# Fourteen modulation blocks of a two-block transformer move from TensorE to VectorE, inside the convolution layer

## The chip, the cores and the metric

One core of one Trainium2 chip runs the whole program. The metric is device microseconds of one launch, the median of several runs. TensorE (PE; its weight loads are PEld), VectorE (DVE), ScalarE (ACT) and GpSimd (POOL) compute; SyncE (SP) issues the weight transfers. All data are 32-bit floats.

## The reference, cut to what matters

Two transformer blocks run one after the other on 256 tokens of width 1024. Each takes its shifts, scales and gates from a condition vector, by one row-vector product per layer (in the second block, twice: it has two layers):

```
mod   = silu(c)     @ w_ada + b_ada      # for the 256 tokens
mod_c = silu(c_ctx) @ w_ada + b_ada      # for the context, of which only some columns are used
```

The first block ends in a convolution layer, which is where most of the change takes place:

```
val, gate = split(h @ w_up, 2)                 # 1024 -> 2 x 2816
gate = depthwise_conv_3x3(gate) + conv_b       # on a 4 x 64 grid of tokens
x = x + gt2 * ((gelu(gate) * val) @ w_down)    # 2816 -> 1024
```

The second block follows: projections, a grouped-query attention (GQA, 8 heads, 2 blocks of 128 queries: 16 score tiles), a recurrent branch, and then, twice, a layer of 16 experts whose weights (400 MB in all) are streamed.

## The kernel before, in words

**Weights.** Every matrix comes through `ring`, six slots of 2 MB. `weight_items` writes the order of the transfers out by hand. SP sends them in this order; before an item it waits until the item six places earlier has been used (`G.last_user`), and nothing behind a waiting item is sent. VectorE and TensorE wait on `slot_full`.

**Modulation blocks.** The products with the condition vectors are cut into 36 blocks of 1024 x 512 (2 MB each). On TensorE, `mod(i)` multiplies the block by `cond`, in which both conditions stand as two of 32 columns: 8 matmuls of 128x32 weights with 512 columns, in four column strips, into one PSUM bank. ScalarE copies the bank to `mrow`; when the next block's `mod` has been issued, `mod_turn` transposes `mrow` with four 128x128 transposes into another bank, and VectorE's `mod(i)` (L1624, L1628) adds the four strips and the bias into `modc`. Blocks 16 to 21 run in the convolution layer, one after each group of four channel tiles; 22 to 29 are work that `gqa_fill` puts into the even score tiles of the attention; 30 to 35 come later.

**Banks.** `Groups` hands out PSUM banks. The four banks of the first ring go round in the order in which TensorE opens them: `open` waits until the use four openings earlier has been read and given back by `give` on the reading engine. It is a strict order: an opening for any purpose takes the next bank.

**Convolution layer.** 22 channel tiles `j` of 128 channels, in six groups `g` of four (the last of two). For each tile TensorE opens a bank for `("ug", j)` and one for `("uv", j)` and runs 8 matmuls for each (L789). ScalarE copies `ug` into a padded grid (L1429) and `uv` into `ff` (L1252); VectorE reads the grid in nine chained steps (L1890, L1892), `conv_done`; ScalarE applies Gelu (L1441), GpSimd multiplies into `ff`, `ff_ready`. At `j` = 12 the context's normalization `norm(3)` runs beside it on TensorE, ScalarE and VectorE. Then the down projection: 22 tiles of 8 matmuls (L810) into the four banks of the second ring, and the residual sum (L1906).

**Attention.** For each of 16 score tiles `i`: TensorE computes the scores of `i + 2` (L525), runs the fill work, then waits for the probabilities of `i` and transposes them (L463); VectorE takes the maximum (L1741) and scales (L1753), ScalarE takes the exponential (L1344).

Of the kernel before, what the change touches and what calls it, by code (L numbers as in the profile page):

```python
# [9 lines left out]
ALU = mybir.AluOpType  # L10
# [4 lines left out]
KD = D // 128  # L15
# [12 lines left out]
A_H, A_KV, A_D = 8, 2, 64  # L28
# [5 lines left out]
EV_KA, EV_QB, EV_VB, EV_OB, EV_GT = 512, 768, 1792, 2304, 2816  # L34


MLA_FILL = {1: ("gk", 0), 3: ("gk", 1), 5: ("gk", 2), 7: ("gk", 3), 9: ("gv", 0), 11: ("gv", 1), 13: ("gv", 2)}
GQA_FILL = {3: 0, 5: 1, 7: 2, 9: 3}

# [130 lines left out]
def weight_items(w):  # L170

    items = []

    def cols(key, a, c0, n, k=KD):
        items.append((key, [((0, k * n), k, a[0:k * 128, c0:c0 + n].rearrange("(k p) n -> p k n", p=128))]))

    def rows(key, a, r0, k, n=D):
        items.append((key, [((0, k * n), k, a[r0:r0 + k * 128, :].rearrange("(k p) n -> p k n", p=128))]))

    def mod(i):  # L180
        src = w["w_ada"][0] if i < 12 else w["w_mod_2"][0] if i < 24 else w["w_mod_2"][1]
        cols(("mod", i), src, (i % 12) * 512, 512)

    mods = iter(range(36))
    for _ in range(4):
        mod(next(mods))
    w_in = w["w_in"][0]
    cols("kvr", w_in, IN_KV, IN_GQ - IN_KV)
    cols("w_ukv", w["w_ukv"][0], 0, 1024, 2)
    cols("qc", w_in, 0, Q_LORA)  # L190
    cols("w_uq", w["w_uq"][0], 0, MLA_H * QH, 3)
    for j in range(MLA_H):
        mod(next(mods))
        if j == 0:
            cols("gk", w_in, IN_GK, 512)
        if j == 4:
            cols("gv", w_in, IN_GV, 512)
    cols("gq", w_in, IN_GQ, 512)
    for _ in range(2):
        mod(next(mods))  # L200
    cols("low", w_in, IN_LOW, 32)
    cols("gr", w_in, IN_GR, 512)
    for _ in range(2):
        mod(next(mods))
    for g in range(2):
        cols(("gate_mla", g), w_in, IN_GATE + 512 * g, 512)
        cols(("gate_gla", g), w_in, IN_GATE + D + 512 * g, 512)
        if g == 0:
            rows("w_br_mla", w["w_br_mla"][0], 0, 4)
            rows("w_br_gla", w["w_br_gla"][0], 0, 4)  # L210
    for g in range(2):
        rows(("w_out", g), w["w_out"][0], 512 * g, 4)
    for g in range(6):
        n = min(512, D_FF - 512 * g)
        cols(("up_gate", g), w["w_up"][0], D_FF + 512 * g, n)
        cols(("up_val", g), w["w_up"][0], 512 * g, n)
        mod(next(mods))
    for g in range(6):
        rows(("down", g), w["w_down"][0], 512 * g, min(4, KF - 4 * g))
    even = w["w_in_even_2"][0]  # L220
    cols("e_k", even, EV_QB + 512, 512)
    cols("e_kv", even, EV_KA, 256)
    cols("e_gt", even, EV_GT, 16)
    cols("e_qa", even, 0, 512)
    cols("e_ob", even, EV_OB, 512)
    for j in range(A_H):
        mod(next(mods))
        if j == 0:
            cols("e_q", even, EV_QB, 512)
    cols("e_vb", even, EV_VB, 512)  # L230
    for i in mods:
        mod(i)
    for g in range(2):
        rows(("e_out", g), w["w_out_even_2"][0], 512 * g, 4)
    cols(("router", 0), w["w_router_2"][0], 0, N_EXP)
    between = []
    mine, items = items, between
    for g in range(2):
        cols(("o_in", g), w["w_in_odd_2"][0], 512 * g, 512)
    items.append(("pool", [((0, TB * 4 * T), TB, w["pool"].rearrange("b p n -> p b n"))]))  # L240
    groups = w["w_pool_grp_2"][0].rearrange("g c e -> (g c) e")
    cols("w_grp", groups, 0, 256)
    cols(("router", 1), w["w_router_2"][1], 0, N_EXP)
    return mine, between


def build(nc, w, consts, out):
# [3 lines left out]
    with ctx:  # L251
# [13 lines left out]
        modc = sb("modc", [128, 3 * 96])  # L265
        cond = sb("cond", [128, 2, KD, 32])
        mrow = sb("mrow", [128, 512])
        gain = sb("gain", [128, 8 * KD])
        rs = sb("rs", [128, T])
        xT = sb("xT", [128, KD, T])  # L270
# [180 lines left out]
        def _(pe):  # L451
# [22 lines left out]
            def mod(i):  # L474

                x = w3(weights(pe, ("mod", i)), KD, 512)
                b = G.open(pe, ("mod", i))
                for half in range(2):
                    for q in range(4):
                        k = q + 4 * half  # L480
                        ins = pe.matmul(b[32 * q:32 * q + 32, :], cond[:, 0 if i < 12 else 1, k, :], x[:, k, :],  # L481
                                        start=(half == 0), stop=(half == 1), skip_group_check=True)
                G.close(ins, ("mod", i))
                G.over(("mod", i))
                if pending:
                    mod_turn()
                pending.append(i)

            def norm(c, second=False):

# [290 lines left out]
            for g in range(6):  # L781
                xg, xv = (w3(weights(pe, (key, g)), KD, min(512, D_FF - 512 * g)) for key in ("up_gate", "up_val"))
                for j in range(min(4, KF - 4 * g)):
                    for tag, x in (("ug", xg), ("uv", xv)):
                        b = G.open(pe, (tag, 4 * g + j))
                        for k in range(KD):
                            if g + j == 0:
                                normed(2, k + 1)
                            ins = pe.matmul(b[:, 0:T], x[:, k, j * 128:j * 128 + 128], hT[:, k, 0:T],  # L789
                                            start=(k == 0), stop=(k == KD - 1))  # L790
                        G.close(ins, (tag, 4 * g + j))
                    if 4 * g + j == CTX_NORM:
                        norm(3)
                G.over(("up_gate", g), ("up_val", g))
                mod(16 + g)
                if 4 * g + 4 == CTX_NORM:

                    pe.wait_ge(sem("ctx2_in"), 16)
                    for i in range(4):
                        b = G.open(pe, ("ct", i))  # L800
                        turn(("ct", i), b, [xc2[:, tb, k * 128:k * 128 + 128] for k in (2 * i, 2 * i + 1)
                                            for tb in range(TB)])
            mod_turn()
            for g in range(6):
                x = w3(weights(pe, ("down", g)), min(4, KF - 4 * g), D)
                for k in range(min(4, KF - 4 * g)):
                    j = 4 * g + k
                    pe.wait_ge(sem("ff_ready"), j + 1)
                    for n in range(KD):
                        ins = pe.matmul(acc[n // 2][:, (n % 2) * T:(n % 2) * T + T], x[:, k, n * 128:n * 128 + 128],  # L810
# [60 lines left out]
                G.read(pe, ("eqT", hp))  # L871

            def gqa_fill(i):
                if i % 2 == 0:
                    mod(22 + i // 2)
                elif i in GQA_FILL:
                    j = GQA_FILL[i]
                    x = w3(weights(pe, "e_q"), KD, 512)
                    b = G.open(pe, ("eq", j))
# [285 lines left out]

        @block.sync
        def _(sp):
            def send(items, limit):
                for n, (key, pieces) in enumerate(items):
                    sl, _ = place[key]  # L1170
                    if limit + n >= SLOTS:
                        sp.wait_ge(done, G.last_user[sequence[limit + n - SLOTS]])
                    for (lo, hi), k, src in pieces:
                        sp.dma_start(ring[:, sl * SLOT + lo:sl * SLOT + hi].rearrange("p (k n) -> p k n", k=k),
                                     src).then_inc(slot_full[sl], 16)
# [63 lines left out]
        def _(act):  # L1239
# [38 lines left out]
            def mod(i):  # L1278

                b = G.take(act, ("mod", i))  # L1280
                if i:
                    act.wait_ge(done, G.number[("mod_t", i - 1)])
                G.give(act.activation(mrow, b, ACT.Copy), ("mod", i))

            act.wait_ge(sem("eps_ready"), 1)
# [135 lines left out]
            for j in range(KF):  # L1421
# [6 lines left out]
                grid = pad[:, j % 3, :].rearrange("p (r c) -> p r c", r=ROWS + 2)[:, 1:ROWS + 1, 1:GRID_W + 1]  # L1428
                G.give(act.copy(grid, b[:, 0:T].rearrange("p (r c) -> p r c", r=ROWS)), ("ug", j))  # L1429
                evict(("uv", j), ff[:, j, :], n=T)  # L1430
                if j % 4 == 3:
                    mod(16 + j // 4)
                if j == CTX_NORM - 1:
                    for i in range(4):
                        evict(("ct", i), xc2T[:, 2 * i:2 * i + 2, :].rearrange("p a b -> p (a b)"))
# [5 lines left out]
                    act.activation(gel[:, (j - 1) % 3, :], gel[:, (j - 1) % 3, :], ACT.Gelu).then_inc(sem("gelu_done"), 1)  # L1441
                if j == CTX_NORM + 2:
                    shift(3, mc(1, 0, 1), hT[:, :, T:2 * T])
            mod(21)
            act.wait_ge(sem("conv_done"), KF)
            act.activation(gel[:, (KF - 1) % 3, :], gel[:, (KF - 1) % 3, :], ACT.Gelu).then_inc(sem("gelu_done"), 1)
            squares(4, xT, lambda k: act.wait_ge(sem("ff_added"), k + 1))
# [43 lines left out]
                                G.take(act, ("eqT", hp))[0:A_D, :]), ("eqT", hp))  # L1491

            def gqa_fill(i):
                if i % 2 == 0:
                    mod(22 + i // 2)
                elif i in GQA_FILL:
                    to_raw(4 + GQA_FILL[i])

            attend("gqa", A_H, A_D ** -0.5, e_prob, e_probT, gqa_fill)
# [106 lines left out]
        def _(dve):  # L1606
# [12 lines left out]
            def mod(i):  # L1619
# [6 lines left out]
                G.read(dve, ("mod_t", i))  # L1626
                bias = vc("b_ada", jj, 4) if which == 0 else vc("b_mod_2", 48 * (which - 1) + jj, 4)
                link(dve.tensor_tensor(to, to, bias.unsqueeze(2).to_broadcast([128, 4, 2]), ALU.add))  # L1628

            def set_gain(i, scale, g):  # L1630
                link(dve.scalar_tensor_tensor(gains(i), scale, 1.0, g, ALU.add, ALU.mult))
# [249 lines left out]
            for j in range(KF):  # L1881
# [14 lines left out]
                if j == CTX_NORM:  # L1896
                    set_gain(4, mc(1, 1, 1), vc("g_norm1_2", 0, KD))
                    norm(3, xc2T, gains(4), hT[:, :, T:2 * T])
                if j % 4 == 3 and j > 3:
                    mod(16 + j // 4 - 1)  # L1900
            mod(20)
            mod(21)
            gate = mc(0, 5)
            for n in range(KD):
                G.take(dve, ("ff", n // 2))
# [92 lines left out]
                                       G.take(dve, ("eqT", hp))[0:A_D, :]), ("eqT", hp))  # L1998

            def gqa_fill(i):  # L2000
                if i % 2 == 0:
                    if i:
                        mod(22 + i // 2 - 1)
                    if i - 1 in GQA_FILL:
                        convolve(4 + GQA_FILL[i - 1])

            attend("gqa", A_H, A_D ** -0.5, e_prob, e_probT, e_oT, gqa_fill)

# [86 lines left out]
            tops(0)  # L2095
            exponents(2)
            keys(2)
            mod(29)
            states(2)
            mod(30)  # L2100
            dve.wait_ge(sem("out_gates"), 1)
# [205 lines left out]
```

## Time and profile before

| | |
|---|---|
| median of 3 runs | 2071.28 us (2069.85 to 2073.32) |
| the profiled execution, its own time | 2072.82 us |
| its span in the trace | 2071.0 us |
| TensorE busy | 1749.7 us, 84% |
| VectorE busy | 495.1 us, 24% |
| convolution layer, up part | 475.7 to 651.7 us |
| convolution layer, down part | 651.7 to 727.8 us |
| GQA attention | 815 to 893 us |
| expert layers | about 1050 us to the end |

Busy shares are means over stages with different limits, so a stage has to be read by itself: the clock that the core was granted, which engine has no gaps there, and what ended the gaps of the others.

### The profile page before, as it was taken

Reading aid. Unit: us, or ns where it says so; the run is one execution under the profiler, and the core shown is the slowest. Engines: PE = TensorE matmul, PEld = TensorE weight load, DVE = VectorE, ACT = ScalarE, POOL = GpSimd, SP = SyncE. Lnnn points to the kernel's source line nnn. Section 1 sums busy time; section 2 is a strip of 40 time slices with the busy share of each in tenths; the row PEclk is TensorE's granted clock in tenths of the full one; section 3 lists DMA queues with packets and bytes.
Section 4 is the critical chain, followed back from the end, with each engine's and each line's share of the span. In section 5 each row is a group of like instructions: output and inputs, shape, how many; then the busy total and the mean of one; then the engine's idle time right before and its main releaser. Section 6 shows DMA issues by size and latency. Waiting matters only on the chain.

```text
span 2071.0 us, 23321 instructions
## 1 busy us (share of the span) xinstructions
PE 1749.7 (84%) x9446; PEld 1069.0 (52%) x9446; DVE 495.1 (24%) x1200; ACT 424.2 (20%) x746; POOL 17.9 (1%) x26
## 2 busy tenths in 40 slices
PE   6999989999999999996878777877788887777776
PEld 4544357887888886553744323432345443233323
DVE  3233145115663036446230000000024000000002
ACT  4222241002131023222221111111123211111111
POOL 0000000000010000000000000000000000000000
PEclk8999897999999999997879988898997888888888
DMA  9425730244556226265279999999955999999995
GB/s 368 159 81 203 288 122 1 82 163 174 183 192 264 80 75 234 89 237 204 104 302 420 423 425 425 424 422 425 425 203 236 403 422 425 424 426 422 424 424 239
DMA packets 129023, 571.76 MB, mean 276 GB/s; under 512 B 11169, under 2 KB 17441, under 8 KB 88002
## 3 DMA queue, kind: packets, MB, share of 16 engines
q1 hardware_dynamic: 127920, 568.67, 68.7%
q10 hardware_dynamic: 1042, 2.24, 0.3%
q8 instruction: 43, 0.70, 0.1%
q14 instruction: 18, 0.15, 0.0%
HBM read 569.83 MB, written 1.05 MB: 276 GB/s over the span
## 4 chain that ended last, share of the span: by engine, by line
PE 58%; DMA 32%; DVE 5%; ACT 2%; issue 2%; SPq 1%; DVEq 0%; ACTq 0%
DMA ring<-in_w_exp_up_dram 24%; PE bank L455 19%; PE bank L789 7%; DMA ring<-in_w_exp_down_dram 6%; PE bank L1075 6%; PE bank L810 4%; PE bank L463 3%; PE bank L481 3%; PE bank L1091 3%; PE bank L1098 2%; PE bank L1137 1%; PE bank L826 1%; PE bank L496 1%; PE bank L525 1%; DMA ring<-in_w_ada_dram 1%
## 5 line engine op out<-in xcount | busy, mean ns | idle before, releaser
L1075 PE MATMUL bank<-ring,arena 128*32 128x512 f32 x2048 | 289.1, 716 | 69.5 <-DMA ring<-in_w_exp_up_dram 51.4
L1091 PE MATMUL bank<-ring,arena 128*32 128x512 f32 x1024 | 163.9, 781 | 72.2 <-DVE arena L2249 45.5
L1075 PEld LDWEIGHTS bank<-ring,arena 128*32 128x32 f32 x2048 | 69.8, 126 | 256.2 <-issue 172.4
L2249 DVE TENSOR_TENSOR arena<-arena,bank 128x256 f32<-128x256 f32 x32 | 13.5, 421 | 656.2 <-ACT arena L1575 656.2
L455 PE MATMUL bank<-ring,hT 128*128 128x512 f32 (+4 forms) x480 | 161.7, 494 | 6.5 <-issue 4.9
L789 PE MATMUL bank<-hT,ring 128*128 128x256 f32 x704 | 156.2, 384 | 4.2 <-ACT hT L1276 4.2
L789 PEld LDWEIGHTS bank<-hT,ring 128*128 128x128 f32 x704 | 135.4, 193 | 24.1 <-issue 5.4
L1098 PE MATMUL bank<-arena 128*128 (+1 forms) x512 | 122.7, 394 | 29.0 <-DVE arena L2253 29.0
L1098 PEld LDWEIGHTS bank<-arena 128*128 128x128 f32 x512 | 97.4, 195 | 75.0 <-issue 58.9
L455 PEld LDWEIGHTS bank<-ring,hT 128*128 128x128 f32 x480 | 87.3, 193 | 76.6 <-issue 66.9
L1091 PEld LDWEIGHTS bank<-ring,arena 128*32 128x32 f32 x1024 | 34.4, 130 | 176.8 <-issue 90.3
L1061 PEld LDWEIGHTS bank<-arena 128*128 128x128 f32 x960 | 113.3, 194 | 1.5
L1061 PE MATMUL bank<-arena 128*128 x960 | 111.2, 275 | 0.0
L455 PE MATMUL bank<-hT,ring 128*128 128x256 f32 (+1 forms) x464 | 108.1, 391 | 0.0
L455 PE MATMUL bank<-arena,ring 128*128 128x256 f32 x416 | 97.3, 390 | 3.8 <-DVE arena L1858 2.1
L455 PEld LDWEIGHTS bank<-hT,ring 128*128 128x128 f32 (+1 forms) x464 | 87.6, 190 | 22.4 <-issue 10.7
L1252 ACT ACTIVATE arena<-bank 128x256 f32<-128x256 f32 (+2 forms) x82 | 38.2, 470 | 271.7 <-PE bank L455 136.0
L1571 ACT COPY arena<-bank 128x512 f32<-128x512 f32 x32 | 32.8, 1025 | 291.1 <-PE bank L1075 291.0
L1892 DVE SCALAR_TENSOR_TENSOR arena<-arena,vcol 128x256 f32<-128x256 f32 x176 | 90.2, 512 | 6.3
L455 PEld LDWEIGHTS bank<-arena,ring 128*128 128x128 f32 x416 | 81.3, 196 | 16.6 <-issue 3.5
L463 PE MATMUL bank<-cst,arena 128*128 128x128 f32 (+2 forms) x326 | 49.7, 293 | 38.4 <-DVEq L2136 10.2
L481 PE MATMUL bank<-ring,cond 128*32 128x512 f32 x576 | 75.2, 642 | 3.6 <-DMA ring<-in_w_ada_dram 3.6
(304 smaller groups left out, 1609.4 us busy)
## 6 DMA issues: line engine op xcount, KB each, us to landing
ring<-in_w_exp_gate_dram SPq DMA_DIRECT2D x128, 1024.0 KB, 20.3
ring<-in_w_exp_up_dram SPq DMA_DIRECT2D x128, 1024.0 KB, 22.4
ring<-in_w_exp_down_dram SPq DMA_DIRECT2D x64, 2048.0 KB, 22.7
ring<-in_w_mod_dram SPq DMA_DIRECT2D x24, 2048.0 KB, 13.7
ring<-in_w_ada_dram SPq DMA_DIRECT2D x12, 2048.0 KB, 13.2
ring<-in_w_up_dram SPq DMA_DIRECT2D x10, 2048.0 KB, 11.4
ring<-in_w_in_dram SPq DMA_DIRECT2D x8, 2048.0 KB, 14.0
ring<-in_w_down_dram SPq DMA_DIRECT2D x5, 2048.0 KB, 12.5
```

Of the source, the lines that this page charges most:

```text
L455: ins = pe.matmul(b, lhs(k), rhs(k), start=(k == 0), stop=(k == n - 1))
L463: ins = pe.transpose(b[0:m, j * p:j * p + p], src, ident[0:p, 0:p])
L481: ins = pe.matmul(b[32 * q:32 * q + 32, :], cond[:, 0 if i < 12 else 1, k, :], x[:, k, :], start=(half == 0), stop=(half == 1), skip_group ...
L789: ins = pe.matmul(b[:, 0:T], x[:, k, j * 128:j * 128 + 128], hT[:, k, 0:T], start=(k == 0), stop=(k == KD - 1))
L810: ins = pe.matmul(acc[n // 2][:, (n % 2) * T:(n % 2) * T + T], x[:, k, n * 128:n * 128 + 128], ff[:, j, :], start=(j == 0 and n % 2 == 0), ...
L1061: ins = pe.matmul(bank[0][:, k * CAP:(k + 1) * CAP], h_tm[:, tb, k * 128:k * 128 + 128], hot_flat[:, bass.ds(e * CAP + tb * N_EXP * CAP, C ...
L1075: ins = pe.matmul(bank[0][32 * q:32 * q + 32, :], xe[:, k * CAP:(k + 1) * CAP], x[:, o:o + 512], start=(k == 0), stop=(k == KD - 1), skip_ ...
L1091: ins = pe.matmul(bank[2 + h][32 * q:32 * q + 32, :], act_t[:, 4 * j + q, :], x[:, q, h * 512:h * 512 + 512], start=(j == 0), stop=(j == 1 ...
L1098: ins = pe.matmul(acc[n // 2][:, (n % 2) * T:(n % 2) * T + T], dsb[:, n // 4, (n % 4) * 128:(n % 4) * 128 + 128], gates_flat[:, bass.ds(e ...
L1252: G.give(act.activation(to, src, func, **kw), name)
L1571: act.copy(gu.rearrange("p (k c) -> p c k", k=4), bank[0].rearrange("p (c k) -> p c k", k=4)).then_inc(sem("gu_copied"), 1)
L1892: ins = dve.scalar_tensor_tensor(y, win, tap(i, j), y, ALU.mult, ALU.add)
```

## The change

Blocks 16 to 29 (`SUMMED`) have only one condition that is used. For these, VectorE multiplies each of the block's eight rows of 128x512 by the condition's column (one value for each partition) and adds it to `msum` (`mod_sum`: one TENSOR_SCALAR and seven SCALAR_TENSOR_TENSOR of 128x512). What is left, the sum over the 128 partitions, is done by TensorE's new `mod_columns`: four matmuls with 128x128 of `msum` as weights and two columns of ones. VectorE's `mod_columns` adds the bias. ScalarE's copy and the transposes are gone for these blocks.

The places change too. Blocks 16 to 20 are summed two rows for each channel tile, after its convolution, and 21 four rows in tiles 20 and 21; 22 to 29 are summed behind the last convolution, beside the down projection, so that the attention has none. TensorE runs `mod_columns(15 + g)` behind tile `j` = 4g + 1 for g = 1 to 5, and 21 to 29 before the even tiles 2 to 18 of the down projection. VectorE reads the result of 16 to 19 behind tiles 7, 11, 15 and 19. The blocks' transfers move accordingly: 22 to 29 go between the pieces of `w_down`; a slot with such a block is free when its sum is done.

```diff
+SUMMED = list(range(16, 30))
+PE_MODS = [i for i in range(36) if i not in SUMMED]
 (order of transfers)
     for g in range(6):
         rows(("down", g), w["w_down"][0], 512 * g, min(4, KF - 4 * g))
+        for _ in range((1, 2, 2, 2, 1, 0)[g]):
+            mod(next(mods))
...
-    for j in range(A_H):
-        mod(next(mods))
-        if j == 0:
-            cols("e_q", even, EV_QB, 512)
+    cols("e_q", even, EV_QB, 512)
 (TensorE)
+            def mod_columns(i):
+                n = SUMMED.index(i)
+                b = G.open(pe, ("mod_t", i))
+                pe.wait_ge(sem("mod_summed"), n + 1)
+                for c in range(4):
+                    ins = pe.matmul(b[:, 2 * c:2 * c + 2], msum[:, n % 4, c * 128:c * 128 + 128], ones[:, 0:2],
+                                    start=True, stop=True, skip_group_check=True)
+                G.close(ins, ("mod_t", i))
...
                     if 4 * g + j == CTX_NORM:
                         norm(3)
+                    if g and j == 1:
+                        mod_columns(15 + g)
                 G.over(("up_gate", g), ("up_val", g))
-                mod(16 + g)
...
-            mod_turn()
             for g in range(6):
...
                     j = 4 * g + k
+                    if j % 2 == 0 and 2 <= j <= 18:
+                        mod_columns(20 + j // 2)
                     pe.wait_ge(sem("ff_ready"), j + 1)
...
             def gqa_fill(i):
-                if i % 2 == 0:
-                    mod(22 + i // 2)
-                elif i in GQA_FILL:
+                if i in GQA_FILL:
 (SP: a slot with a summed block)
+                    sp.wait_ge(sem("mod_summed"), SUMMED.index(key[1]) + 1)
 (VectorE)
+            def mod_sum(i, lo, hi):
+                n = SUMMED.index(i)
+                a, which = msum[:, n % 4, :], 0 if i < 12 else 1
...
+                if lo == 0:
+                    if n >= 4:
+                        dve.wait_ge(done, G.number[("mod_t", SUMMED[n - 4])])
+                    dve.wait_ge(slot_full[sl], count)
+                for k in range(lo, hi):
+                    if k == 0:
+                        ins = dve.tensor_scalar(a, x[:, 0, :], cond[:, which, 0, 0:1], None, ALU.mult)
+                    else:
+                        ins = dve.scalar_tensor_tensor(a, x[:, k, :], cond[:, which, k, 0:1], a, ALU.mult, ALU.add)
+                    if k < KD - 1:
+                        link(ins)
+                if hi == KD:
+                    ins.then_inc(sem("mod_summed"), 1)
+            def mod_columns(i):
...
+                b = G.take(dve, ("mod_t", i))
...
+                G.give(dve.tensor_tensor(to, b[:, 0:8].rearrange("p (j r) -> p j r", r=2)[:, :, 0], bias, ALU.add),
+                       ("mod_t", i))
 (VectorE, in the loop over tiles j, behind the nine steps)
-                if j % 4 == 3 and j > 3:
-                    mod(16 + j // 4 - 1)
-            mod(20)
-            mod(21)
+                if j < 20:
+                    mod_sum(16 + j // 4, 2 * (j % 4), 2 * (j % 4) + 2)
+                    if j % 4 == 3 and j > 3:
+                        mod_columns(15 + j // 4)
+                else:
+                    mod_sum(21, 4 * (j - 20), 4 * (j - 20) + 4)
+            mod_columns(20)
+            for i in range(22, 30):
+                mod_sum(i, 0, KD)
+                mod_columns(i - 1)
+            mod_columns(29)
```

A smaller scratch area for dynamic transfers (1024 bytes) makes room for `msum`; no transfer of this kernel is issued by GpSimd.

## Rows read from the trace of the kernel before

**Rows 1.** Windows: stage, busy us of each engine, granted clock, DMA share, GB/s.
```profile
475.70:651.70 176.00, 175.15 (x857) 145.13 (x858) 108.58 (x224) 41.55 (x103) 17.19 (x22) 0.98 0.53 194
651.70:731.00 79.30, 79.30 (x370) 69.73 (x368) 3.58 (x10) 4.38 (x9) 0.49 (x1) 1.00 0.44 158
815.00:898.40 83.40, 76.95 (x422) 40.51 (x423) 38.53 (x117) 24.09 (x54) 0.00 (x0) 0.92 0.50 183
1050.00:2071.00 1021.00, 787.68 (x5014) 388.57 (x5014) 89.75 (x169) 187.56 (x258) 0.00 (x0) 0.86 0.94 389
```

**Rows 2.** Timeline, TensorE, convolution layer: start, us, instruction, [idle before].
```profile
475.71 30.80 PE L789 MATMUL bank<-hT,ring 128*128 128x256 f32 x128 [4.20 <-ACT hT L1276]
...
508.30 27.89 PE L789 MATMUL bank<-hT,ring 128*128 128x256 f32 x128
...
537.97 0.66 PE L463 MATMUL bank<-cst,mrow 128*128 128x128 f32 x4
538.47 27.79 PE L789 MATMUL bank<-hT,ring 128*128 128x256 f32 x128
...
647.88 1.92 PE L481 MATMUL bank<-ring,cond 128*32 128x512 f32 x16
...
651.69 76.14 PE L810 MATMUL bank<-arena,ring 128*128 128x256 f32 x352
```

**Rows 3.** Timeline, one channel tile: ScalarE's copy, then VectorE's nine steps.
```profile
518.96 0.38 ACT L1429 COPY arena<-bank 128x256 f32<-128x256 f32 x1 [2.77 <-PE bank L789]
519.37 0.41 DVE L1890 TENSOR_SCALAR arena<-arena,vcol 128x256 f32<-128x256 f32 x1 [1.98 <-ACT arena L1429]
519.82 4.47 DVE L1892 SCALAR_TENSOR_TENSOR arena<-arena,vcol 128x256 f32<-128x256 f32 x8
```

**Rows 4.** Timeline, VectorE, the same operations at 128x512, linked one to the next.
```profile
773.10 0.49 DVE L1931 TENSOR_SCALAR arena<-arena,vcol 128x512 f32<-128x512 f32 x1 [13.06 <-ACT arena L1467]
773.62 0.75 DVE L1932 SCALAR_TENSOR_TENSOR arena<-arena,vcol 128x512 f32<-128x512 f32 x1
774.41 0.75 DVE L1933 SCALAR_TENSOR_TENSOR arena<-arena,vcol 128x512 f32<-128x512 f32 x1
```

**Rows 5.** Timeline, TensorE, small matmuls with 128x128 weights (first and last of 12).
```profile
893.75 0.39 PE L891 MATMUL bank<-arena,cst 128*128 128x4 f32 x2
...
896.23 0.37 PE L893 MATMUL bank<-arena,cst 128*128 128x8 f32 x2
```

**Rows 6.** Windows behind an idle stretch of TensorE (columns as in rows 1).
```profile
475.70:477.70 2.00, 1.99 (x5) 1.65 (x6) 2.00 (x6) 2.00 (x6) 0.00 (x0) 0.50 1.05 385
...
482.00:489.00 7.00, 7.00 (x34) 6.17 (x33) 4.29 (x9) 0.76 (x2) 0.00 (x0) 1.00 0.55 201
```

**Rows 7.** Timeline, TensorE, the attention's transposes with a block, without, at low clock.
```profile
820.28 0.63 PE L463 MATMUL bank<-cst,arena 128*128 128x128 f32 x4 [0.36 <-DVE arena L1753]
...
823.16 1.08 PE L463 MATMUL bank<-cst,arena 128*128 128x128 f32 x4 [1.20 <-DVE arena L1753]
...
826.18 3.64 PE L481 MATMUL bank<-ring,cond 128*32 128x512 f32 x16
...
830.25 0.60 PE L463 MATMUL bank<-cst,arena 128*128 128x128 f32 x4
...
835.39 0.60 PE L463 MATMUL bank<-cst,arena 128*128 128x128 f32 x4
...
866.66 0.60 PE L463 MATMUL bank<-cst,arena 128*128 128x128 f32 x4
...
870.59 0.60 PE L463 MATMUL bank<-cst,arena 128*128 128x128 f32 x4
...
873.44 0.63 PE L463 MATMUL bank<-cst,arena 128*128 128x128 f32 x4 [1.20 <-DVE arena L1753]
...
890.48 0.63 PE L463 MATMUL bank<-cst,arena 128*128 128x128 f32 x4 [1.47 <-DVE arena L1753]
```

**Rows 8.** DMA issues: KB each, us from issue to landing.
```profile
ring<-in_w_mod_dram SPq DMA_DIRECT2D x24, 2048.0 KB, 13.7
```

More of the change, by code:

```diff
@@ L267, in build @@
         mrow = sb("mrow", [128, 512])
+        msum = sb("msum", [128, 4, 512])
         gain = sb("gain", [128, 8 * KD])
@@ L1167, in _, with free @@
         def _(sp):
+            def free(key):
+                if key[0] == "mod" and key[1] in SUMMED:
+                    sp.wait_ge(sem("mod_summed"), SUMMED.index(key[1]) + 1)
+                else:
+                    sp.wait_ge(done, G.last_user[key])
             def send(items, limit):
@@ L1171, in send @@
                     if limit + n >= SLOTS:
-                        sp.wait_ge(done, G.last_user[sequence[limit + n - SLOTS]])
+                        free(sequence[limit + n - SLOTS])
                     for (lo, hi), k, src in pieces:
@@ L1281, in mod @@
                 if i:
-                    act.wait_ge(done, G.number[("mod_t", i - 1)])
+                    act.wait_ge(done, G.number[("mod_t", PE_MODS[PE_MODS.index(i) - 1])])
                 G.give(act.activation(mrow, b, ACT.Copy), ("mod", i))
@@ L1430, in _ @@
                 evict(("uv", j), ff[:, j, :], n=T)
-                if j % 4 == 3:
-                    mod(16 + j // 4)
                 if j == CTX_NORM - 1:
@@ L1493, in gqa_fill @@
             def gqa_fill(i):
-                if i % 2 == 0:
-                    mod(22 + i // 2)
-                elif i in GQA_FILL:
+                if i in GQA_FILL:
                     to_raw(4 + GQA_FILL[i])
@@ L1628, in mod @@
                 link(dve.tensor_tensor(to, to, bias.unsqueeze(2).to_broadcast([128, 4, 2]), ALU.add))
+            def mod_sum(i, lo, hi):
+                n = SUMMED.index(i)
+                a, which = msum[:, n % 4, :], 0 if i < 12 else 1
+                sl, count = place[("mod", i)]
+                x = w3(ring[:, sl * SLOT:(sl + 1) * SLOT], KD, 512)
+                if lo == 0:
[12 more added lines that the diff above has]
+            def mod_columns(i):
+                which, jj = i // 12, (i % 12) * 4
+                to = modc[:, 96 * which + 2 * jj:96 * which + 2 * jj + 8].rearrange("p (j r) -> p j r", r=2)[:, :, 0]
+                b = G.take(dve, ("mod_t", i))
+                bias = vc("b_ada", jj, 4) if which == 0 else vc("b_mod_2", 48 * (which - 1) + jj, 4)
+                G.give(dve.tensor_tensor(to, b[:, 0:8].rearrange("p (j r) -> p j r", r=2)[:, :, 0], bias, ALU.add),
+                       ("mod_t", i))
             def set_gain(i, scale, g):
@@ L1898, in _ @@
                     norm(3, xc2T, gains(4), hT[:, :, T:2 * T])
-                if j % 4 == 3 and j > 3:
-                    mod(16 + j // 4 - 1)
-            mod(20)
-            mod(21)
+                if j < 20:
+                    mod_sum(16 + j // 4, 2 * (j % 4), 2 * (j % 4) + 2)
+                    if j % 4 == 3 and j > 3:
+                        mod_columns(15 + j // 4)
+                else:
+                    mod_sum(21, 4 * (j - 20), 4 * (j - 20) + 4)
[4 more added lines that the diff above has]
+            mod_columns(29)
+            for i in range(16, 30):
+                G.read(dve, ("mod_t", i))
             gate = mc(0, 5)
@@ L2000, in gqa_fill @@
             def gqa_fill(i):
[L2001 to L2005, printed above, removed]
+                if i % 2 == 0 and i - 1 in GQA_FILL:
+                    convolve(4 + GQA_FILL[i - 1])
             attend("gqa", A_H, A_D ** -0.5, e_prob, e_probT, e_oT, gqa_fill)
@@ L2097, in _ @@
             keys(2)
-            mod(29)
             states(2)
@@ L2292 @@
     from concourse.bass_utils import run_bass_kernel_spmd as _run
-    nc = _bacc.Bacc("TRN2", target_bir_lowering=False, num_devices=1)
+    nc = _bacc.Bacc("TRN2", target_bir_lowering=False, num_devices=1, dynamic_dma_scratch_size=1024)
     arrays, w = {}, {}
```

## The prediction

> **What bounds the kernel now.** I read the windows by stage first. In the up part of the convolution layer TensorE is busy for 175.15 of 176.00 us at a granted clock of 0.98, in the down part for all of 79.30 us; VectorE is busy for 108.58 us in the one and for 3.58 in the other [rows 1]. So TensorE sets the pace of the layer, and a microsecond taken from it there is a microsecond of the kernel as long as nothing makes it wait instead. The attention is different: TensorE is busy for 76.95 of 83.40 us, but at 0.92 of its clock and partly with fill work [rows 1]. From 1050 us on the expert weights come at 389 GB/s with the DMA engines 94% busy [rows 1]; the ring holds only six slots, and its last items before the experts keep their order, so I take the rest of the kernel to move by what the earlier stages gain or lose.
>
> The second view is the timeline of TensorE. Four channel tiles (128 records) take 27.8 us, 6.9 each, 3.45 for `ug` and 3.45 for `uv`; between the stretches stand the blocks [rows 2]. The third is the timeline of one tile on ScalarE and VectorE: the copy starts at 518.96, the nine steps end at 519.82 + 4.47 = 524.29, so 5.3 us from `ug` to a finished tile, after a wait of 1.98 us for the copy [rows 3]: VectorE has 2.0 us free for each tile.
>
> **What is removed on TensorE in the up part.** The gaps between the stretches are what the blocks cost there: 506.5 to 508.3 is 1.8 us, 536.2 to 538.5 is 2.3 (three more are like it), 647.9 to 651.7 is 3.8, with the last transposes waiting for `mrow` [rows 2]. 1.8 + 4 x 2.3 + 3.8 = 15 us: **-15**.
>
> **What TensorE gets instead.** Four matmuls with 128x128 weights and two columns. The nearest rows are twelve such matmuls with 4 to 8 columns, from 893.75 to 896.23 + 0.37: about 0.22 us each [rows 5]. So 0.9 us for a block: 5 in the up part, **+4.5**, and 9 in the down part, **+8**. Below that the cost can't lie by more than the load that may hide behind a running matmul (0.1 each, 14 x 0.4 = 6 us); above it I see nothing.
>
> **What VectorE gets.** The operation on 128x512 with a column of factors is in the trace: TENSOR_SCALAR 0.49, SCALAR_TENSOR_TENSOR 0.75, and linked ones start 0.79 after each other [rows 4]. Two rows of a block cost 1.6 us, a whole block 0.52 + 7 x 0.79 = 6.05. The Trainium skill ("VectorE: DVE Perf Modes", on the fixed latency of TRN2) gives (N + 151) / 0.96 ns for a 32-bit operation on two tensors, 691 ns at 512; by it, an estimate, a block would be 0.52 + 7 x 0.73 = 5.6 us. The row says 751, and the row goes into the sum; neither changes which engine ends last.
>
> In the up part a tile on VectorE is then 4.9 + 1.6 = 6.5 us against 6.9 on TensorE [rows 3, 4]: it still fits, with 0.4 to spare. At tile 12 VectorE also has the context's normalization and falls behind by some 3 us, which it has not made up by tile 15.
>
> **The wait that comes in.** This decides. The first ring has four banks, taken in turn. From group 1 on TensorE opens a bank for `mod_columns(15 + g)` behind tile 4g + 1. The next openings are `ug` and `uv` of 4g + 2, `ug` of 4g + 3, and the fourth, `uv` of 4g + 3, is the same bank again. VectorE gives it back only behind tile 4g + 3: behind that tile's nine steps and two rows of a sum. And these steps need the `ug` of the same tile, which TensorE has only just finished. So TensorE stands before `uv(4g + 3)` from the end of `ug(4g + 3)` until VectorE is through: 0.1 to the copy, 5.3 to the end of the nine steps [rows 3], 1.6 for the two rows [rows 4], about 0.2 for the bias and 0.15 back to TensorE: 7.3 us when the steps meet no GpSimd product (4.13 instead of 4.47) a little less. In the order before there was no such loop, since the transposes were opened behind `uv(4g + 3)` and read behind the same tile. Queued behind the waiting matmuls on TensorE are all later tiles; ScalarE's eviction of `uv` and the Gelu wait with them, and SP's next weights. It happens for g = 1, 2, 3 and 4 (block 20's bank is only needed again in the down part): three times about 7.2, and at g = 3, where VectorE is late from the normalization, about 9. Together **+31**. Lower bound 4 x 6.9 = 28, with VectorE always free; upper 36, if its lag also stands at g = 4.
>
> A stall of this length costs more than itself. Behind the 4.20 us in which TensorE was idle before the layer, its granted clock was 0.50 (1.2 of 2.4 GHz) from 475.7 to 477.7 and 1.00 from 482 on [rows 6]; the first stretch took 30.80 us where the others take 27.8 [rows 2]: 3.0 lost. Four stalls of 7 us and more: **+12**; below it nothing, if the clock stays up. The Trainium skill ("TensorE: Matmul & The Clock Gate", on oscillation) says that a matmul loop which idles in every round meets a throttled clock in every round; the rows agree for the one stall that they show in this layer, and by that rule all four would pay.
>
> Up part: -15 + 4.5 + 31 + 12 = **+32.5**.
>
> **The down part.** VectorE, idle there before [rows 1], has eight blocks to sum, 6.05 + 0.2 each. TensorE asks for one every two tiles, 2 x 3.45 + 0.9 = 7.8 us (76.14 / 22 = 3.46 for a tile, [rows 2]). VectorE starts about 6 us late, behind tile 21 and four rows of block 21, but block 22 is asked for only 15 us in, so the sums stay ahead. The transfers: 13.7 us from issue to landing for a block [rows 8]; those of 27 and 28 stand in SP's order behind `down 3`, whose slot comes free when TensorE has done tile 7, near 31 us; they land near 45, when VectorE would have begun at 37. That uses up most of its lead and TensorE still doesn't wait. So only the +8. If the transfers come later by another 10 us, TensorE waits about that long.
>
> **The attention.** Removed: eight blocks of fill. At full clock they are 1.9 and 0.66 us each [rows 2], some 20 us, but they partly covered a loop that VectorE and ScalarE set: with a block, one score tile follows the last after 3.93 us (866.66 to 870.59), without any fill after 2.85 (870.59 to 873.44) [rows 7]. Four tiles with projection fill stay at 5.14 (830.25 to 835.39). The 15 pitches would come to 4 x 5.14 + 11 x 2.9 + 3 for the output products = 55.5 us, against 70.2 from the first to the last transposes (820.28 to 890.48, [rows 7]), -14.7 if the clock stays up. But the trace shows it falling exactly where there was no fill: at 823.16 the transposes take 1.08 instead of 0.60, and the block behind them 3.64 instead of 1.92 [rows 7]. At 1.2 GHz a tile's transposes and scores alone are 3.2 us, about 1.1 more for each pitch; all eleven cold would give back 12. I take a bit less than half of that, **-10**, with bounds -15 and -3. Behind the attention one set of transposes is saved, 0.66 [rows 2]: **-0.6**.
>
> **Sum.** +32.5 + 8 - 10 - 0.6 = +30 us. On the profiled execution's 2072.8 (span 2071.0 and 1.8 around it) that is 2102.8; that execution was 1.5 us above the median of the three runs, so **2101 us**.
>
> **The rivals.** *No stall at the bank* (faster): if VectorE's read of the column bank did not stand behind the tile whose `uv` waits for it, TensorE would run on, and the 31 and 12 fall away: -15 + 4.5 + 8 - 10 - 0.6 = -13, 2058 us. It decides at whether the bank is back before `ug(4g + 3)` ends; for it speaks that VectorE has free time in each tile, against it the order written in the code. Chance 5%. *Stall, but the clock holds*: 2089 us; against it rows 6. 13%. *The attention gives almost nothing*, because it runs cold without fill: 2108 us; rows 7 speak for it. 15%. *VectorE or its transfers end last in the down part too*, with 10 us of waiting: 2111 us; 27 and 28 landing late speak for it, the 7.8 against 6.25 us a block against it. 12%. My case as summed: 53%; 2% for something that leaves no change.
>
> **Range.** The three slower rivals lie at 2089, 2108 and 2111; with the bounds of the attention (5 less, 7 more) and of the stalls (3 less, 5 more) the range is 2086 to 2114. It leaves out the faster rival, the cases that come together and the tails. About 0.2% (4 us) is what a measurement of this kernel can tell from no change: faster 0.05, same 0.02, slower 0.93.
>
> **What the profile after would show.** Four gaps of TensorE of 7 to 9 us, before the `uv` of tiles 7, 11, 15 and 19, released by VectorE's addition of the bias; a granted clock of about 0.5 for some microseconds behind each. The up part near 208 us instead of 176, the down part near 84 with no gap released by VectorE or DMA, the attention near 73. The sums at 0.75 us for a SCALAR_TENSOR_TENSOR. I would be wrong if the gaps are absent or last only 1 or 2 us, if VectorE's operations on a ring slot are slower than on the arena, or if the attention shrinks by the full 20 us.

## The result, and the profile after

The changed kernel takes 2100.09 us (median of four runs, 2098.45 to 2101.34) against 2071.6 before (four runs, the three of the table above and one more): slower, ratio 1.0138 with a 95% interval of 1.0119 to 1.0156. Forecast were 2101 us and a range of 2086 to 2114. The profiled execution took 2101.34 us, its span is 2099.6 us.

First the stages, in windows of the kernel after. As before, the columns are the length, then the busy time of TensorE, its weight loads, VectorE, ScalarE and GpSimd, then granted clock, DMA share and GB/s.

```profile
473.90:675.90 202.00, 173.77 (x770) 150.27 (x770) 135.08 (x258) 37.06 (x94) 16.45 (x20) 0.91 0.44 157
675.90:764.40 88.50, 88.49 (x449) 78.64 (x447) 56.00 (x91) 5.53 (x12) 1.46 (x2) 1.00 0.93 341
764.40:853.40 89.00, 87.49 (x393) 71.31 (x393) 41.33 (x105) 22.25 (x42) 0.00 (x0) 0.94 0.39 137
853.40:919.00 65.60, 57.74 (x224) 32.50 (x224) 33.00 (x87) 18.81 (x45) 0.00 (x0) 0.83 0.15 54
919.00:930.20 11.20, 11.13 (x67) 10.88 (x65) 5.65 (x20) 1.19 (x2) 0.00 (x0) 0.64 0.00 0
```

In the up part, TensorE, which had no gaps [rows 1], is now idle for 28 of 202 us, and its clock is 0.91 instead of 0.98. VectorE is busy for only 135 of those 202 us: over the stage as a whole it is not short of time. What TensorE waited for in the convolution layer, with us in total, times and the longest, and where the gaps lie in its timeline:

```profile
PE bank L801 <- DVE modc L1669: 28.2, 4, 8.3
```

```profile
518.33 0.95 PE L497 MATMUL bank<-cst,msum 128*128 128x2 f32 x8
519.13 10.61 PE L801 MATMUL bank<-hT,ring 128*128 128x256 f32 x48
536.40 19.92 PE L801 MATMUL bank<-hT,ring 128*128 128x256 f32 x80 [6.66 <-DVE modc L1669]
556.16 0.95 PE L497 MATMUL bank<-cst,msum 128*128 128x2 f32 x8
...
618.72 19.72 PE L801 MATMUL bank<-hT,ring 128*128 128x256 f32 x80 [8.26 <-DVE modc L1669]
...
656.36 19.68 PE L801 MATMUL bank<-hT,ring 128*128 128x256 f32 x80 [6.66 <-DVE modc L1669]
```

Behind the small matmuls (L497) come 48 records, three groups of 8 matmuls (a matmul leaves two records in the trace): `ug` and `uv` of tile 4g + 2 and `ug` of 4g + 3. The fourth group, `uv` of 4g + 3, waits. There are four such gaps (the one at 574.23, also 6.66, is not shown), 28.2 us in all, each released by L1669, VectorE's addition of the bias. What VectorE and ScalarE do in the first gap, from their timelines:

```profile
529.78 0.37 ACT L1447 COPY arena<-bank 128x256 f32<-128x256 f32 x1 [2.77 <-PE bank L801]
530.24 0.41 DVE L1932 TENSOR_SCALAR arena<-arena,vcol 128x256 f32<-128x256 f32 x1 [0.54 <-ACT arena L1447]
530.69 4.13 DVE L1934 SCALAR_TENSOR_TENSOR arena<-arena,vcol 128x256 f32<-128x256 f32 x8
534.74 1.53 DVE L1657 SCALAR_TENSOR_TENSOR msum<-ring,cond,msum 128x512 f32<-128x512 f32 x2
536.19 0.15 DVE L1669 TENSOR_TENSOR modc<-bank,vcol 128x4 f32<-128x4 f32 x1
```

VectorE was idle for 0.54 us before it, waiting for the copy: the loop runs from TensorE's `ug` over ScalarE's copy, the nine steps and two rows to the read that frees the bank for `uv` of the same tile. The windows behind the gap show what it does to the clock:

```profile
536.40:541.40 5.00, 5.00 (x12) 3.98 (x13) 0.00 (x0) 0.00 (x0) 0.00 (x0) 0.51 0.00 0
541.40:546.40 5.00, 5.00 (x25) 4.41 (x24) 0.00 (x0) 1.06 (x3) 0.72 (x1) 1.00 0.50 158
```

At 1.2 GHz twelve records run in 5 us, at 2.4 GHz twenty-five. The 80 records behind the gap take 19.92 us instead of 17.4 (80 x 27.8 / 128, from [rows 2]): 2.5 us lost, and 2.3 behind each of the last two.

The down part keeps TensorE busy. The timeline of VectorE at its end, though, shows it waiting for blocks from the DMA (here 27 and 29; before it, 2.96 us for 25):

```profile
721.65 0.49 DVE L1655 TENSOR_SCALAR msum<-ring,cond 128x512 f32<-128x512 f32 x1 [5.63 <-DMA ring<-in_w_mod_dram]
722.17 5.47 DVE L1657 SCALAR_TENSOR_TENSOR msum<-ring,cond,msum 128x512 f32<-128x512 f32 x7
...
737.57 0.49 DVE L1655 TENSOR_SCALAR msum<-ring,cond 128x512 f32<-128x512 f32 x1 [3.87 <-DMA ring<-in_w_mod_dram]
738.09 5.48 DVE L1657 SCALAR_TENSOR_TENSOR msum<-ring,cond,msum 128x512 f32<-128x512 f32 x7
...
747.05 0.16 DVE L1669 TENSOR_TENSOR modc<-bank,vcol 128x4 f32<-128x4 f32 x1 [3.42 <-PE bank L497]
```

The last sum ends at 743.6, and TensorE takes it at 746.1: 2.5 us to spare.

The stages in the two profiled executions, each from TensorE's first instruction to the next stage's first (the down part begins behind block 20's small matmuls; not every stage that differs was touched by the change, see the last section):

| stage | before | after | difference |
|---|---|---|---|
| until the up part begins | 475.7 | 473.9 | -1.8 |
| up part | 176.0 | 202.8 | +26.8 |
| down part | 76.0 | 84.1 | +8.1 |
| normalizations and projections | 87.6 | 92.6 | +5.0 |
| attention | 78.5 | 65.7 | -12.8 |
| gate matmuls and transposes behind it | 7.3 | 11.1 | +3.8 |
| to the first expert | 149.7 | 149.4 | -0.3 |
| experts, to the end of the span | 1020.2 | 1020.1 | -0.1 |

### The profile page after: what moved, and what is told of

The parts are those of the page before. It is cut to its first block, busy times and chain, and to the rows that moved or that the text cites. A ratio compares the mean times of both kernels' runs of the same rounds, so it can differ in the third digit from the quotient of the medians.

```text
span 2099.6 us, 23046 instructions
## 1 busy us (share of the span) xinstructions
PE 1746.4 (83%) x9278; PEld 1084.3 (52%) x9278; DVE 571.8 (27%) x1298; ACT 416.2 (20%) x732; POOL 18.1 (1%) x26
## 3 DMA queue, kind: packets, MB, share of 16 engines
HBM read 569.83 MB, written 1.05 MB: 272 GB/s over the span
## 4 chain that ended last, share of the span: by engine, by line
PE 57%; DMA 30%; DVE 7%; ACT 2%; issue 2%; SPq 1%; DVEq 0%; ACTq 0%
DMA ring<-in_w_exp_up_dram 25%; PE bank L457 19%; PE bank L801 7%; PE bank L1087 6%; DMA ring<-in_w_exp_down_dram 4%; PE bank L824 4%; PE bank L465 3%; PE bank L1103 2%; PE bank L1110 2%; PE bank L483 2%; PE bank L840 1%; PE bank L1149 1%; PE bank L537 1%; PE bank L508 1%; PE bank L1073 1%
## 5 line engine op out<-in xcount | busy, mean ns | idle before, releaser
L801 PE MATMUL bank<-hT,ring 128*128 128x256 f32 x704 | 166.5, 400 | 32.4 <-DVE modc L1669 28.2
L801 PEld LDWEIGHTS bank<-hT,ring 128*128 128x128 f32 x704 | 141.4, 202 | 55.5 <-DVE modc L1669 29.8
L457 PEld LDWEIGHTS bank<-hT,ring 128*128 128x128 f32 (+1 forms) x464 | 89.3, 194 | 23.8 <-issue 11.5
L457 PE MATMUL bank<-arena,ring 128*128 128x256 f32 x416 | 97.4, 390 | 3.8 <-DVE arena L1900 2.1
L1584 ACT COPY arena<-bank 128x512 f32<-128x512 f32 x32 | 32.8, 1024 | 289.9 <-PE bank L1087 289.9
L824 PE MATMUL bank<-arena,ring 128*128 128x256 f32 x352 | 78.4, 381 | 0.0
```

Of the source, the lines that this page charges most:

```text
L457: ins = pe.matmul(b, lhs(k), rhs(k), start=(k == 0), stop=(k == n - 1))
L1584: act.copy(gu.rearrange("p (k c) -> p c k", k=4), bank[0].rearrange("p (c k) -> p c k", k=4)).then_inc(sem("gu_copied"), 1)
```

## The experiments

The theory was that the order of the banks makes TensorE wait; the main rival, that VectorE's extra work makes the layer slower. In the runs of the kernel before that went with the experiments the medians were 2072.4 us, single runs from 2062.4 to 2078.7, so the ratios carry the verdicts and the stages of the profiles the causes.

**TensorE opens the bank later.**

```diff
-                    if g and j == 1:
+                    if g and j == (3 if g < 5 else 1):
                         mod_columns(15 + g)
```

> TensorE opens the column bank of blocks 16 to 19 one step later, behind the uv of tile 4g + 3 instead of behind tile 4g + 1; VectorE's work and its order are untouched. Theory (the bank's turn makes TensorE wait): the four gaps of 6.66 to 8.26 us are gone, and with them the low clock behind them (about 2.4 us each): 2100 - 28 - 10 = 2062 us. Rival (VectorE's extra 1.6 us per tile is what the layer waits for): nothing changes, 2100 us, since VectorE does the same work in the same order.

Measured: 2067.81 us, ratio 0.9985 (0.9969 to 1.0001). The gaps before `uv` are gone, the up part is 165.9 us long:

```profile
533.65 27.87 PE L801 MATMUL bank<-hT,ring 128*128 128x256 f32 x128
...
564.72 0.66 PE L465 MATMUL bank<-cst,arena 128*128 128x128 f32 x4 [1.05 <-DVE modc L1669]
```

VectorE did the same work in the same order, so the rival falls. What is left of the wait is one of 1.05 us, at the transposes for the context behind group 2. The median is 5.8 us above the 2062 that were expected; the normalization stage, which no edit touches, is 89.3 us here, and the rest is not accounted for.

**VectorE reads the bank earlier.**

```diff
-                    if j % 4 == 3 and j > 3:
+                    if j % 4 == 1 and j > 3:
                         mod_columns(15 + j // 4)
```

> The other side of the same wait: VectorE reads the column bank of blocks 16 to 19 two tiles earlier, behind tile 4g + 1, TensorE's order is untouched. Theory: VectorE is at that place at about the time when TensorE has closed the bank, so no gap on either engine: 2062 us, as with the bank opened later. Rival (VectorE's work): 2100 us. If VectorE has to wait there for TensorE for more than the 0.4 us that it has to spare for each tile, something between.

Measured: 2063.62 us, ratio 0.9953 (0.9936 to 0.9971): faster than before, by half a per cent. The up part takes 164.3 us, and no wait of TensorE for VectorE is left in it. Two tiles of VectorE in its timeline:

```profile
519.73 0.41 DVE L1932 TENSOR_SCALAR arena<-arena,vcol 128x256 f32<-128x256 f32 x1 [1.17 <-ACT arena L1447]
520.18 4.47 DVE L1934 SCALAR_TENSOR_TENSOR arena<-arena,vcol 128x256 f32<-128x256 f32 x8
524.58 1.52 DVE L1657 SCALAR_TENSOR_TENSOR msum<-ring,cond,msum 128x512 f32<-128x512 f32 x2
526.70 0.41 DVE L1932 TENSOR_SCALAR arena<-arena,vcol 128x256 f32<-128x256 f32 x1 [0.59 <-ACT arena L1447]
```

It is idle for 0.59 us before the next tile's steps, waiting for the copy: the sums fit into a tile, closely.

**Half of VectorE's rows in the up part** (four of eight rows of blocks 16 to 20 are left out).

```diff
-                for k in range(lo, hi):
+                for k in range(lo, hi, step):        # step = 2 for blocks 16 to 20
```

> VectorE sums only four of the eight rows of blocks 16 to 21 (one operation for each tile instead of two); the order of openings and reads is that of the change. Those modulation values are incomplete. Theory: each of the four gaps gets shorter by one operation of 0.79 us and stays: 2100 - 4 x 0.8 = 2097 us, a microsecond or two less if the late tile 12 catches up. Rival (VectorE's work sets the pace): half of the extra work gone gives back about half of the loss in the layer, 13 us or more: 2087 us or less.

(Block 21 kept its eight rows, unlike in the expectation; its sum begins behind the last gap.) Measured: 2095.04 us, ratio 1.0121 (1.0082 to 1.0161). Three of the gaps are still there and 0.8 us shorter each, and the one at g = 3 is 2.1 us shorter:

```profile
532.83 20.18 PE L801 MATMUL bank<-hT,ring 128*128 128x256 f32 x80 [5.87 <-DVE modc L1669]
...
613.07 19.32 PE L801 MATMUL bank<-hT,ring 128*128 128x256 f32 x80 [6.17 <-DVE modc L1669]
```

Half the work gave back 4.1 us in the up part (198.7), not half of the 26.8 lost.

**Matmuls in the gaps.**

```diff
                     for tag, x in (("ug", xg), ("uv", xv)):
+                        if tag == "uv" and j == 3 and g:
+                            for k in range(18 if g == 3 else 14):
+                                pe.matmul(acc[3][:, 0:T], x[:, k % KD, j * 128:j * 128 + 128], hT[:, k % KD, 0:T],
+                                          start=True, stop=True, skip_group_check=True)
                         b = G.open(pe, (tag, 4 * g + j))
```

> The gaps stay, but TensorE fills them with 14 (at g = 3: 18) matmuls of 128x256 into a bank that is not in use, 0.43 us each. Theory (the gap costs more than itself, because the clock is at 1.2 GHz behind it): the uv matmuls still start when VectorE has read the bank, the clock stays at 2.4 GHz, and 4 x 2.4 = 9.6 us come back: 2090 us. Rival (the clock behind a gap costs nothing, or comes from something else): 2100 us.

Measured: 2092.85 us, ratio 1.0113 (1.0074 to 1.0152). The timeline of TensorE at the first gap:

```profile
525.11 6.21 PE L799 MATMUL bank<-hT,ring 128*128 128x256 f32 x28
531.93 17.53 PE L805 MATMUL bank<-hT,ring 128*128 128x256 f32 x80 [0.61 <-DVE modc L1673]
```

And a window behind it:

```profile
531.93:536.93 5.00, 5.00 (x23) 4.43 (x24) 0.00 (x0) 0.69 (x2) 0.47 (x1) 1.00 0.05 7
```

The tile waits as before, but the clock behind it is 1.00, and the 80 records take 17.53 instead of 19.92 us. The up part is 193.6 us, 9.2 shorter: the price of the low clock behind the gaps, with the gaps themselves unchanged. The medians differ by 7.2 us. Stages that the edit leaves alone differ too between the two profiled executions (the normalization stage is 94.3 us here against 92.6), so the remaining 2 us are not accounted for.

**Only the blocks of the up part** (22 to 29 in the attention as before; order of transfers, fill work and reads restored; VectorE reads early).

```diff
-SUMMED = list(range(16, 30))
+SUMMED = list(range(16, 22))
...
             def gqa_fill(i):
-                if i in GQA_FILL:
+                if i % 2 == 0:
+                    mod(22 + i // 2)
+                elif i in GQA_FILL:
```

> Only blocks 16 to 21 are summed on VectorE (with VectorE's early read, so without the wait for the bank); 22 to 29 stay as fill in the attention, as before. Theory: the up part gives 15 us for 4 us of small matmuls, the down part keeps one block (0.9), the attention and what is behind it stay as before: -10 us, 2061 us, no worse than the version with all fourteen blocks. Rival (the attention's blocks are where the gain lies): this version loses the attention's 10 us and stays near 2070 us.

Measured: 2062.0 us, ratio 0.9962 (0.9944 to 0.9979), within noise the same as with all fourteen (2063.62). Up part 164.6 us, down part 77.0, attention 78.7, the matmuls behind it 7.3.

**Only the blocks beside the down projection** (16 to 21 on TensorE as before).

```diff
-SUMMED = list(range(16, 30))
+SUMMED = list(range(22, 30))
...
                 G.over(("up_gate", g), ("up_val", g))
+                mod(16 + g)
```

> The other half: blocks 16 to 21 on TensorE as before, 22 to 29 summed on VectorE beside the down projection. Theory: 8 x 0.8 = 6.5 us more in the down part, 12 less in the attention, 4 lost again behind the attention at the low clock: within 3 us of before, 2069 us. Rival (moving the attention's blocks off TensorE is worth their own 20 us): 2058 us or less.

Measured: 2072.92 us, ratio 1.0000 (0.9985 to 1.0016). Its windows of the down part, the attention and what follows:

```profile
646.70:729.90 83.20, 83.20 (x419) 74.11 (x418) 49.34 (x80) 1.70 (x5) 0.55 (x1) 1.00 0.88 320
...
819.10:884.80 65.70, 57.79 (x224) 32.74 (x224) 32.98 (x87) 18.81 (x45) 0.00 (x0) 0.83 0.15 54
884.80:896.00 11.20, 11.17 (x66) 10.92 (x64) 5.57 (x20) 1.20 (x2) 0.00 (x0) 0.64 0.00 0
```

The attention is 12.8 us shorter than before. The down part is 7.1 longer (83.1 against 76.0), and 3.9 are lost behind the attention at a clock of 0.64. Together these come to -1.8 us, and the normalization stage, which no edit touches, is 1.7 longer in this execution. The medians are the same, with an interval of 3 us either way, so at most that much is left of eight blocks.

**Matmuls in the attention's waits**, with all fourteen blocks and VectorE's early read.

```diff
                     b = G.open(pe, (tag, "pt", i))
+                    if tag == "gqa" and i not in GQA_FILL:
+                        for k in range(3):
+                            pe.matmul(b[:, 0:T], hT[:, k, 0:128], hT[:, k, 0:T], start=True, stop=True,
+                                      skip_group_check=True)
                     pe.wait_ge(sem(tag + "_prob"), i + 1)
```

> All fourteen blocks with VectorE's early read, and in the twelve score tiles that have no projection fill TensorE runs three matmuls of 128x256 (1.3 us) into the bank that the transposes of that tile then overwrite, while it waits for the probabilities. Theory (the attention and the small matmuls behind it run partly at 1.2 GHz because TensorE idles): the clock of the stage goes from about 0.8 to near 1, the stage behind it from 11.4 to 7.5 us, together 4 to 6 us less than without: 2058 us. Rival (the loop over VectorE and ScalarE sets the pace and the clock is no matter): the added 1.3 us are hidden at best, no gain, 2064 us or a few more.

Measured: 2056.29 us, ratio 0.9935 (0.9910 to 0.9961), the lowest median here. The attention and what follows in its trace, and below in that of the same version without these matmuls (VectorE's early read):

```profile
807.30:872.30 65.00, 63.52 (x296) 41.56 (x297) 32.93 (x87) 18.80 (x45) 0.00 (x0) 1.00 0.15 55
872.30:881.10 8.80, 8.80 (x67) 8.79 (x65) 5.78 (x20) 1.20 (x2) 0.00 (x0) 0.81 0.00 0
...
806.60:873.70 67.10, 59.24 (x225) 33.16 (x225) 32.99 (x87) 18.80 (x45) 0.00 (x0) 0.78 0.15 53
873.70:885.10 11.40, 11.33 (x67) 11.12 (x65) 5.62 (x20) 1.19 (x2) 0.00 (x0) 0.63 0.00 0
```

The clock of the attention is 1.00, where the same version without these matmuls has 0.78. The attention itself gains only 2.2 us (65.0 against 67.2), or 0.6 against the shortest of the six profiled executions that have no blocks there (65.7 to 67.4); the stage behind it gains 2.6 (8.8 against 11.4). Why the attention gains so little was not separated: in its tiles TensorE's waits for VectorE fall from 7.1 to 0.6 us, because the added matmuls, 1.4 us a tile, stand in their place, and TensorE is now busy for 63.52 of 65.00 us. The two stages make 4.8 us of the 7.3 between the medians; the rest is not accounted for.

## Why the prediction was right

**The step that decided was right.** The four gaps are where the order of openings and reads put them, before `uv` of tiles 7, 11, 15 and 19, with the longer one at g = 3. Two edits that leave VectorE's work as it is and break the loop from either side remove them; halving the work does not. They come to 28.2 us where the sum had 31: about 0.5 less for each of the three equal gaps, partly because the nine steps took 4.13 + 0.45 us at these places, where no GpSimd product ran beside them, and 8.3 instead of 9 at g = 3.

**The low clock behind them** was set at 12 us, 3.0 a gap, from the stall before the layer. It is 2.4 a gap; filling the gaps gave 9.2 back. The term was right in kind and a fifth too large. The rule of the Trainium skill that was cited beside it ("TensorE: Matmul & The Clock Gate", on oscillation) holds here: the gap recurs, and the fall of the clock with it. In the first 5 us behind the four gaps the granted clock was 0.51, 0.54, 0.55 and 0.56.

**TensorE's terms.** Fifteen microseconds for the blocks and about 0.2 for a small matmul hold. The step from one instruction to the next is 0.80 us a block (518.33 to 519.13), so 4.0 instead of 4.5 in the up part. -15 + 4.0 + 28.2 + 9.6 is +26.8, what was measured; +32.5 was predicted.

**VectorE's price** was taken from rows of the same operation elsewhere, and a median of 752 ns over 98 operations confirms it: reading a ring slot costs nothing extra.

```profile
L1657 DVE SCALAR_TENSOR_TENSOR msum<-ring,cond,msum x98: 736/752/1160, 486.0 to 742.8; 128x512 f32<-128x512 f32 x98
```

**The down part**: +8 predicted, +8.1 measured, with the blocks' transfers late as forecast (VectorE waits 12.5 us in all, for 25, 27 and 29) and no wait of TensorE. The lead had shrunk to 2.5 us, so the rival of a wait there was not far off.

**The attention**: -10 for it and -0.6 behind it were predicted; -12.8 and +3.8 were measured, together -9.0. The second term had the wrong sign: the sum had the low clock in the attention only, and it shows at least as much in the dense stage behind it, whose clock fell from 1.00 to 0.64. Its window in the kernel before:

```profile
893.75:901.09 7.34, 7.27 (x67) 7.05 (x65) 5.61 (x20) 1.19 (x2) 0.00 (x0) 1.00 1.05 386
```

**What the sum did not have**: +5.0 us in the normalization and projection stage, and -1.8 before the layer. So the agreement of the total within 1 us is partly luck, errors that cancel: 6 us too much in the up part against 5 us that nobody had counted and 1.6 at the attention. The 5.0 and the -1.8 are no larger than what these stages differ between executions whatever the version (last section), so no run here shows that the change caused them.

## What to carry to other kernels

When banks are handed out in strict turn, count the openings between the one that you insert and its bank's next turn, and ask whether the read that frees it stands behind work that needs one of those openings. Such a loop costs a pass through the other engines: here 6.7 us, and still 5.9 with half of the added work. Moving work from a busy engine to an idle one has to be priced stage by stage: the blocks that left the convolution layer were worth 10 us, the eight that left the attention next to nothing, because the attention gained 12.8 us, the small matmuls that replaced the blocks cost the dense down part 7.1, and the stage behind the attention, whose clock was no longer kept up, cost 3.9. The gaps in this dense matmul stage cost 2.4 us each beyond their length of 6.7 to 8.3; look at the first matmuls behind a gap.

## What the runs showed of the hardware

The granted clock also fell where TensorE had no gap. It fell twice in the normalization and projection stage after the change, each time during or just behind 32 records of matmuls with 16 columns, and TensorE is busy for all of these windows:

```profile
792.00:796.00 4.00, 4.00 (x19) 3.45 (x19) 0.17 (x1) 1.06 (x3) 0.00 (x0) 0.73 0.01 2
...
808.00:814.00 6.00, 6.00 (x38) 5.77 (x37) 5.79 (x10) 1.43 (x3) 0.00 (x0) 0.74 0.72 250
814.00:822.00 8.00, 8.00 (x30) 6.68 (x30) 2.39 (x6) 0.00 (x0) 0.00 (x0) 0.77 0.21 77
```

In the profiled execution of the kernel before the same instructions ran at 1.00:

```profile
760.00:766.00 6.00, 6.00 (x29) 5.30 (x28) 0.04 (x1) 0.00 (x0) 0.00 (x0) 1.00 0.00 0
...
774.00:780.00 6.00, 6.00 (x43) 5.66 (x43) 5.79 (x10) 0.63 (x2) 0.00 (x0) 1.00 0.87 311
780.00:788.00 8.00, 8.00 (x30) 5.36 (x29) 4.10 (x15) 1.00 (x4) 0.00 (x0) 1.00 0.42 134
```

The stage took 87.6, 92.6, 89.3 or 94.3 us in the profiled executions, with the same matmuls in it, and neither the gaps nor the blocks' place sorts them: 87.6 before, with VectorE's early read, with only the up part's blocks and with the attention's waits filled, 89.3 with TensorE's late opening, with half the rows and with only the down part's blocks, 92.6 and 94.3 with the gaps empty and with the gaps filled. What decides it was not tried and stays open. It is a few microseconds either way for which no edit here accounts. Two more stages that no edit touches differ as much over the nine profiled executions: what stands before the up part takes 469.6 to 475.7 us, and the experts to the end of the span 1018.7 to 1026.1. So a total of a single profiled execution should not be read to less than that.
